# Rows of two experts picked by products of zeros and ones, spare products ahead of the ranks, and own buffers for the second pair of inverses

## The chip, the cores and the metric

The kernel runs on one core of one Trainium2 chip. The metric is the device time of one execution in microseconds. Most executions of a kernel lie close together; three runs of the kernel before went from 1340.12 to 1352.53 us. TensorE's clock is granted at one of two levels, 1.2 or 2.4 GHz; the profile gives the mean of a stretch as a share of the upper one.

## The reference

Two layers on 512 tokens of 1024 numbers, all in float32. Layer 0 mixes tokens with windowed attention, layer 1 with a bidirectional gated DeltaNet; each ends with a mixture of 32 experts.

```python
def hierarchical_moe(h, w_group, b_group, w_expert, b_expert, w_gate, w_up, w_down):
    ...
    g_prob, g_idx = lax.top_k(jax.nn.softmax(g_logits, axis=-1), 1)
    ...
    e_prob, e_idx = lax.top_k(jax.nn.softmax(e_sel, axis=-1), TOP_K)
    gate = g_prob * e_prob / jnp.sum(e_prob, axis=-1, keepdims=True)
    ...
    hid = jax.nn.silu(jnp.einsum('td,edf->tef', t, w_gate)) * jnp.einsum('td,edf->tef', t, w_up)
    hid = hid * combine[..., None].astype(hid.dtype)
    return jnp.einsum('tef,efd->td', hid, w_down).reshape(B, S, D)
```

Each token goes to one of four groups of eight experts and there to two experts. In the DeltaNet, every chunk of 64 tokens needs the solution of a triangular system with ones on the diagonal, for eight heads and two directions:

```python
    kb = k * beta[..., None]
    L = jnp.where(strict, jnp.einsum('bhnid,bhnjd->bhnij', kb, k) * decay, 0.0)
    a_mat = L + jnp.eye(C, dtype=L.dtype)
    ...
    sol = lax.linalg.triangular_solve(a_mat, rhs, left_side=True, lower=True, unit_diagonal=True)
```

## The kernel before, in words

The program writes every engine's instruction order out by hand and joins them with semaphores. An engine executes its list in order, so an instruction that waits holds up all behind it; the same holds for the DMAs that SP issues.

*Experts (functions `moe_*`, both layers).* The normalised rows `hn` (four tiles of 128 tokens) are stored to `h_rows` in HBM by POOL. TensorE computes the router's logits (`route_pe`, L358). VectorE chooses group and experts (`first_max`, L1102 to L1107) and gives the one-hots `oh[:, k]` of first and second choice. TensorE sums them to ranks (L979 to L988); VectorE compares each token's rank with the slot numbers (`at_slot`, L1138, eight operations), and TensorE turns these into a list of 64 row numbers per expert (L991), which VectorE converts to `idx_i` (L1144). POOL then gathers each expert's rows from `h_rows` (L882, four buffers), TensorE turns them (`turn`, L998), ScalarE copies them to `xgt` (`take`, L1075), TensorE multiplies with gate and up weights (L1006; its semaphore is `up`), ScalarE and VectorE form the hidden rows, TensorE multiplies with the down weights (L1015), VectorE copies the result (L1167), and POOL scatters it to HBM (L889).

*Weights.* Each expert has 2 MB of gate and up weights and 1 MB of down weights, all loaded by SP (`load_gate_up`, L2148, and `load_down`, L2154). Gate and up weights have seven homes: parts of `ring` and `arena`, and `ht`, `hn` and `x`. Experts 0 to 6 go in as soon as their homes are free; expert 5 goes to `hn`, after `hn` has been stored and turned (`kept_rows`, L2164), and is the last of these in SP's list. From expert 7 on, the load of expert e waits for `up` of the expert that had the home before.

*Inverses (functions `inverse_*`).* For each of two halves of the heads, four chunks of 128 tokens (the kernel's own chunk, one triangle of a 128x128 matrix for each direction) are inverted, in two pairs one after the other (p even, then p odd; `first` is p even). A chunk of a pair is a `slot`. At each level l from 1 to 6 (`TOP`), TensorE makes the product `y` of the level's part `lm` and the inverse so far `r` (`by_side`, L1547), VectorE forms `w_low` from it, TensorE makes a second product `un` with the turned inverse `st_low`, and VectorE updates `r` and `s_low` (L2069, L2073). TensorE turns `s_low` (L1554) and ScalarE copies it to `st_low` (L1770). POOL masks `lm` for the next level (L1872). At the top level POOL sums the diagonal blocks in `lm` (`top_pool`), ScalarE and VectorE copy the parts to `s_buf` (L1781, L2080), and `last_m` turns the whole inverse (L1524). A chunk's seeds (`st` and `r` of level 1) come from `first_m` on TensorE and `first_st_r` on VectorE (L2027 to L2031). For the second pair both stand behind the whole of the first pair, and `last_m` of the first pair stands between the level 1 products `y` and `un` of the second.

Of the kernel before, what the change touches and what calls it, by code (L numbers as in the profile page):

```python
# [39 lines left out]
AHEAD = 4  # L40
SLOT = (2 * KC * F) + FC * D
# [3 lines left out]
def build(nc, ap, out):  # L45
    ctx = ExitStack()
    with ctx:
# [756 lines left out]
        entries = cut(at_y, 2, TT, 2 * EXPERTS)  # L804
        key = cut(at_hidden, TT, EXPERTS)
# [12 lines left out]
        PER = dict(most=1, stored=16 * TT, routed=TT, logits=TT, pool_c=1, dve=2, exp_g=1, exp_e=1, onehots=1,  # L818
# [15 lines left out]
        def rows_in(l, e):  # L834

            return 16 * (EXPERTS // AHEAD * l + e // AHEAD + 1)

# [32 lines left out]
        def moe_pool(pool, l, o):  # L870
# [23 lines left out]
            for e in range(AHEAD):  # L894
                gather(e)
            for e in range(EXPERTS):
                if e + AHEAD < EXPERTS:
                    gather(e + AHEAD)
# [76 lines left out]

        def moe_pe(pe, l):
            pe.wait_ge(s["onehots"], 1 + l * PER["onehots"])
# [42 lines left out]

            def turn(e):
                pe.wait_ge(xg_full[e % AHEAD], rows_in(l, e))
                if e:
                    pe.wait_ge(s["xgt"], e + l * PER["xgt"])
# [10 lines left out]
            def body(e):  # L1035
# [4 lines left out]
                if e < EXPERTS - 1:  # L1040
# [19 lines left out]
            turn(0)  # L1060
# [5 lines left out]
        def moe_act(act, l):  # L1066
# [27 lines left out]
        def moe_dve(dve, l, o):  # L1094
# [177 lines left out]
        def sides_of(v):  # L1272
            return flat_view(v)[:, 0:HH * HB].rearrange("p (h n) -> p h n", h=HH)

        w_low, st_low = [sides_of(v) for v in w_buf], [sides_of(v) for v in st_buf]
        r_buf = ([sides_of(v) for v in r_even], r_odd)
# [290 lines left out]
        def inverse_pe(pe, p):  # L1567
# [5 lines left out]
            for l in range(1, LEVELS):  # L1573
                for slot in range(2):
                    pe.wait_ge(g["r"], at_level(p, l, slot))
                    if l < TOP:
                        pe.wait_ge(g["lm"], below_top(p, l, slot))
                    by_side(pe, 3 * slot, lm[slot] if l < TOP else lt_of(2 * p + slot), r_buf[l % 2][slot],
                            across=l == TOP).then_inc(g["y"], 1)
                if first and l == 1:  # L1580
# [8 lines left out]
                for slot in range(2):  # L1589
# [162 lines left out]
        def inverse_act(act, p):  # L1752
# [4 lines left out]
            for l in range(1, LEVELS):  # L1757
                if l < TOP:
                    for slot in range(2):
# [3 lines left out]
                        act.activation(flat(r_buf[(l + 1) % 2][slot]), flat(r_buf[l % 2][slot]), ACT.Copy,  # L1763
# [3 lines left out]
                for slot in range(2):  # L1767
                    if l >= 2:
                        act.wait_ge(g["t"], at_level(p, l - 1, slot))
                        act.copy(flat(st_low[slot]), bank[3 * slot + 2][:, 0:HH * HB]).then_inc(g["se"], 1)  # L1770
                    elif not first:
                        last_m_act(act, p - 1, slot)
                if l < TOP:
                    for slot in range(2):
                        act.activation(flat(s_low[slot]), flat(r_buf[l % 2][slot]), ACT.Copy,
                                       scale=move[:, l:l + 1]).then_inc(g["rb"], 1)
                else:
                    for slot in range(2):
                        act.wait_ge(g["top"], 2 * p + slot + 1)
                        for side in SIDES:  # L1780
                            last = act.copy(s_buf[slot][side, :, side], lm[slot][side, :, :])  # L1781
# [65 lines left out]
        def top_pool(pool, o, p, slot):  # L1847

            pool.wait_ge(g["y"], at_level(p, TOP - 1, slot))
            pool.wait_ge(g["r"], at_level(p, TOP, slot))  # L1850
            o.step(pool.tensor_tensor(lm[slot], r_buf[TOP % 2][slot], by_head_side(unit), ALU.subtract))
            pool.wait_ge(g["sn"], at_level(p, TOP - 1, slot))
            pool.tensor_tensor(lm[slot], lm[slot], s_low[slot], ALU.add).then_inc(g["top"], 1)

        def inverse_pool(pool, o, p):
# [7 lines left out]
            for l in range(1, TOP):  # L1863
                for slot in range(2):
                    n = 2 * p + slot
                    if l == 1:
                        pool.wait_ge(g["lt_side"], n + 1)
                        if p:
                            pool.wait_ge(g["top_kept"], 2 * (p - 1) + slot + 1)
                    else:  # L1870
                        pool.wait_ge(g["y"], at_level(p, l - 1, slot))
                    pool.tensor_tensor(lm[slot], lt_side_of(n), by_head_side(level[l]), ALU.mult).then_inc(g["lm"], 1)  # L1872
# [3 lines left out]
                if first and l == 3:  # L1876
                    select_pool(pool, 2 * p + 3)
            for slot in range(2):
# [144 lines left out]
        def first_st_r(dve, o, n, b):  # L2023
            dve.wait_ge(g["lt_side"], n + 1)
            if n % 4 >= 2:
                dve.wait_ge(g["un"], at_level(n // 2 - 1, TOP, n % 2))
            dve.tensor_tensor(st_low[n % 2], lt_side_of(n), by_head_side(seed), ALU.mult)  # L2027
            dve.wait_ge(g["m1"], n + 1)
            o.step(dve.tensor_tensor(r_odd[n % 2], sides_in(bank[b]), by_head_side(seed), ALU.mult))
# [388 lines left out]
```

## Time and profile before

| | us |
|---|---|
| median of three runs | 1347.16 (1340.12 to 1352.53) |
| the profiled execution's own time | 1347.07 |
| its span, first to last instruction | 1345.5 |
| PE busy in the span | 1166.3 (87%) |
| DVE / ACT / POOL busy | 538.2 / 393.7 / 367.9 |
| mean granted TensorE clock | 0.928 |
| moved by DMA | 278.84 MB, a mean of 207 GB/s |

Times inside the trace count from the span's start. PE is TensorE's matmul, PEld its weight load, DVE is VectorE, ACT ScalarE, POOL GpSimd, SPq the queue of DMAs that SP issues. An f32 product appears as two instructions, a transpose as one. Busy time on PE contains pipelined, overlapping instructions, so the spacing of many in a row is the better price of one. DMA share is the mean busy share of 16 DMA engines.

### The profile page before, as it was taken

What the parts mean: (1) busy time and instruction counts of PE and PEld (TensorE: products, weight loads), DVE (VectorE), ACT (ScalarE), POOL (GpSimd) and SP (SyncE); (2) the same over time, 40 slices, a digit from 0 to 9 for tenths busy, and PEclk for the clock granted to TensorE, in tenths of its full rate; (3) what the DMA queues carried; (4) which work ended last, traced back from release to release, by engine and by line L of the source; (5) the groups of instructions that cost most, each with busy time, mean ns of one, the idle gap of its engine ahead of it and who ended that gap; (6) DMA issues with size and microseconds to landing.
All of it is one profiled execution on the core that took longest, in us unless ns stands there. A gap on an engine that the chain in (4) does not pass through costs nothing.

```text
span 1345.5 us, 21991 instructions
## 1 busy us (share of the span) xinstructions
PE 1166.3 (87%) x8965; PEld 846.5 (63%) x8965; DVE 538.2 (40%) x1202; ACT 393.7 (29%) x868; POOL 367.9 (27%) x416
## 2 busy tenths in 40 slices
PE   5979999769999884789789999789999589999882
PEld 4856778645555442668478887588888555555441
DVE  4555863411111113555565455664464401111113
ACT  3425650111111111254355354553441111111100
POOL 1322001022222221046534257534210112222210
PEclk9989999779999998789899999889999689999887
DMA  7121016889999998211000111000447889999996
GB/s 229 63 69 63 1 71 264 342 300 389 376 384 391 372 394 321 102 63 63 1 3 2 64 63 63 2 3 2 158 169 298 359 292 380 386 393 379 383 390 242
DMA packets 68117, 278.84 MB, mean 207 GB/s; under 512 B 17068, under 2 KB 17164, under 8 KB 43440
## 3 DMA queue, kind: packets, MB, share of 16 engines
q1 hardware_dynamic: 56480, 255.89, 50.1%
q0 software_dynamic: 11392, 21.00, 4.7%
q8 instruction: 73, 1.20, 0.4%
q10 hardware_dynamic: 144, 0.52, 0.1%
q14 instruction: 28, 0.23, 0.1%
HBM read 266.88 MB, written 27.26 MB: 219 GB/s over the span
## 4 chain that ended last, share of the span: by engine, by line
PE 64%; DMA 13%; DVE 10%; SPq 6%; ACT 4%; issue 2%; POOL 1%; DVEq 0%; POOLq 0%; ACTq 0%
PE bank L1006 12%; PE bank L142 8%; PE bank L144 8%; PE bank L143 8%; PE bank L1015 5%; DMA hn<-in_moe_w_up 5%; SPq L2148 4%; PE bank L1519 4%; PE bank L998 3%; PE bank L1547 3%; DMA x<-in_moe_w_up 3%; DMA ht<-in_moe_w_up 2%; PE bank L504 2%; PE bank L485 2%; PE bank L280 1%
## 5 line engine op out<-in xcount | busy, mean ns | idle before, releaser
L889 POOL DMA_INDIRECT y_rows<-arena,idx_i x64 | 64.6, 1009 | 352.3 <-DVE arena L1167 352.3
L1171 DVE TENSOR_TENSOR arena<-arena,bank 128x128 f32<-128x128 f32 x64 | 18.4, 288 | 278.1 <-ACT arena L1082 278.1
L1082 ACT ACTIVATE arena<-bank 128x128 f32<-128x128 f32 x64 | 17.7, 277 | 370.7 <-PE bank L1006 226.9
L144 PE MATMUL bank<-ring_r,ht_r 128*128 128x512 f32 x288 | 113.8, 395 | 0.0
L1006 PE MATMUL bank<-ring,arena 128*64 128x256 f32 x832 | 102.5, 398 | 7.0 <-DMA ring<-in_moe_w_up 6.0
L1167 DVE COPY arena<-bank 128x512 f32<-128x512 f32 x64 | 44.3, 692 | 144.2 <-PE bank L1015 144.2
L142 PE MATMUL bank<-ring_r,arena_r 128*128 128x512 f32 (+1 forms) x228 | 92.4, 405 | 9.0 <-DVE ring_r L166 5.5
L143 PE MATMUL bank<-ring_r,arena_r 128*128 128x512 f32 x224 | 88.7, 396 | 0.0
L998 PEld LDWEIGHTS bank<-ident,arena 64*128 64x128 f32 x512 | 61.3, 201 | 42.9 <-issue 25.1
L998 PE MATMUL bank<-ident,arena 64*128 64x64 f32 x512 | 70.1, 278 | 17.4 <-DMA arena<-h_rows,idx_i 17.4
L1006 PEld LDWEIGHTS bank<-ring,arena 128*64 128x64 f32 x832 | 58.0, 137 | 42.7 <-DMA ring<-in_moe_w_up 6.7
L143 PE MATMUL bank<-ht_r,ring_r 128*128 128x512 f32 (+1 forms) x224 | 81.8, 365 | 0.0
L882 POOL DMA_INDIRECT arena<-h_rows,idx_i x64 | 61.0, 953 | 67.0 <-DVE idx_i L1144 39.8
L1944 DVE SCALAR_TENSOR_TENSOR arena<-bank,arena 128x511 f32<-128x511 f32 (+1 forms) x72 | 54.0, 750 | 51.1 <-ACT arena L1653 49.4
L1547 PE MATMUL bank<-arena 64*64 64x64 f32 x1408 | 57.2, 236 | 16.6 <-DVE arena L2031 12.8
L1547 PEld LDWEIGHTS bank<-arena 64*64 64x64 f32 x1408 | 50.9, 148 | 25.1 <-DVE arena L2031 14.1
L144 PEld LDWEIGHTS bank<-ring_r,ht_r 128*128 128x128 f32 x288 | 54.9, 191 | 11.9
L1075 ACT COPY arena<-bank 128x512 f32<-128x512 f32 x64 | 37.4, 585 | 82.5 <-PE bank L998 82.5
L142 PE MATMUL bank<-ring_r 128*128 128x512 f32 (+1 forms) x144 | 56.6, 393 | 4.2 <-DVE ht_r L300 2.2
L166 POOL TENSOR_TENSOR ring_r<-ring,ring_r 128x1024 fp32r<-128x1024 f32 x24 | 57.0, 2400 | 2.6 <-ACT ring_r L160 2.6
L280 PE MATMUL bank<-ident,hn 128*128 128x128 f32 x192 | 29.1, 301 | 32.7 <-DVE hn L270 30.6
L142 PEld LDWEIGHTS bank<-ring_r,arena_r 128*128 128x128 f32 (+1 forms) x228 | 43.6, 191 | 20.7 <-ACT arena_r L287 5.0
(316 smaller groups left out, 2391.5 us busy)
## 6 DMA issues: line engine op xcount, KB each, us to landing
ring<-in_moe_w_gate SPq DMA_DIRECT2D x26, 1024.0 KB
ring<-in_moe_w_up SPq DMA_DIRECT2D x26, 1024.0 KB
arena<-in_moe_w_down SPq DMA_DIRECT2D x24, 1024.0 KB
ring<-in_moe_w_down SPq DMA_DIRECT2D x24, 1024.0 KB
ring<-in_gdn_w_in SPq DMA_DIRECT2D x8, 2048.0 KB, 8.3
arena<-in_moe_w_gate SPq DMA_DIRECT2D x10, 1024.0 KB
arena<-in_moe_w_up SPq DMA_DIRECT2D x10, 1024.0 KB
ht<-in_moe_w_gate SPq DMA_DIRECT2D x10, 1024.0 KB
```

What stands on the lines that cost most here:

```text
L142: pe.matmul(dst, a[0], b[0], start=start, stop=False)
L143: pe.matmul(dst, a[0], b[1], start=False, stop=False)
L144: return pe.matmul(dst, a[1], b[0], start=False, stop=stop)
L166: eng.tensor_tensor(panel(n, False, True)[:, c, :], panel(n)[:, c, :], panel(n, True, True)[:, c, :].bitcast(F32), ALU.subtract).then_inc( ...
L882: pool.indirect_dma_start(out=rows_of(e), out_offset=None, in_=h_rows[l], in_offset=bass.IndirectOffsetOnAxis(ap=idx_i[0:SLOTS, 0, e:e + 1 ...
L889: pool.indirect_dma_start(out=y_rows[l], out_offset=bass.IndirectOffsetOnAxis(ap=idx_i[:, 1, e:e + 1], axis=0), in_=y_out[:, e % RING, :], ...
L998: last = pe.transpose(bank[0][:, c * SLOTS:(c + 1) * SLOTS], rows_of(e)[:, c::KC], ident[at, at])
L1006: last = pe.matmul(bank[1][m * SLOTS:(m + 1) * SLOTS, 0:2 * P].rearrange("p (w n) -> p w n", w=2), xgt[:, i, c * SLOTS:(c + 1) * SLOTS], w ...
L1015: last = pe.matmul(bank[3][half * SLOTS:(half + 1) * SLOTS, :], hidden_t[:, i, m * SLOTS:(m + 1) * SLOTS], d[:, m, half * HALF:(half + 1) ...
L1519: last = pe.matmul(bank[b][:, h * P:(h + 1) * P], lhs(h), rhs(h), start=True, stop=True)
L1547: last = pe.matmul(bank[b][to, h * HB:(h + 1) * HB], lhs[side, h, to] if across else lhs[side, h, :], rhs[side, h, :], start=True, stop=True)
L1944: last = dve.scalar_tensor_tensor(out=acc, in0=bank[U % 4][:, of], scalar=tap(k, unit), in1=acc, op0=ALU.mult, op1=ALU.add)
```

## The change

*Routing.* Experts 0 and 1 (`EARLY = 2`) no longer have their rows gathered. VectorE multiplies `at_slot` with the one-hots of these two experts for both choices and adds the results: `picked` holds, for each token, a one in the slot that it takes. TensorE multiplies `hn` with it (`pick_rows`, 8 parts of the model width by 4 token tiles), which gives the turned rows of both experts at once in banks 0 and 5, and ScalarE takes each expert's half in two copies. The gathers start with expert 2; `rows_in` counts accordingly. As `hn` is read by these products, the load of expert 5's weights into it now waits for them. Six products with the router's weights, whose result nobody reads, stand on TensorE ahead of the ranks.

*Inverses.* The second pair's `st`, `r` of level 1 and the top-level sum have own buffers (second halves of buffers that were half used). `first_m` of the second pair follows the first pair's top product `y`, in banks 6 and 7; `first_st_r` follows on VectorE ahead of the top level's copies; the level 1 masks of the second pair stand on POOL ahead of the top sums; `last_m` of the first pair moves behind the product `un` of level 1.

```diff
         def rows_in(l, e):
-            return 16 * (EXPERTS // AHEAD * l + e // AHEAD + 1)
+            made = e % AHEAD < EARLY
+            return 16 * ((EXPERTS // AHEAD - made) * l + e // AHEAD + 1 - made)
...
-                if e >= AHEAD:
+                if e >= EARLY + AHEAD:
                     pool.wait_ge(s["turned"], e - AHEAD + 1 + l * PER["turned"])
...
-            for e in range(AHEAD):
+            for e in range(EARLY, EARLY + AHEAD):
                 gather(e)
...
         def moe_pe(pe, l):
+            for _ in range(6):
+                pe.matmul(bank[3][:, 0:KC * (GROUPS + EXPERTS)], ones[:, :], router[:, l].rearrange("p c n -> p (c n)"),
+                          start=True, stop=True)
             pe.wait_ge(s["onehots"], 1 + l * PER["onehots"])
...
+            def pick_rows():
+                pe.wait_ge(s["picked"], 1 + l * PER["picked"])
+                for c in range(KC):
+                    for t in range(TT):
+                        last = pe.matmul(pick_bank(c)[:, c % 4 * P:(c % 4 + 1) * P], hn[:, t, c::KC],
+                                         picked[:, t, :], start=t == 0, stop=t == TT - 1)
+                last.then_inc(s["turned"], EARLY)
...
-                if e < EXPERTS - 1:
+                if EARLY <= e + 1 < EXPERTS:
                     turn(e + 1)
...
-            turn(0)
+            pick_rows()
...
             def take(e):
                 act.wait_ge(s["turned"], e + 1 + l * PER["turned"])
-                act.copy(xgt[:, e % RING, :], bank[0][:, :]).then_inc(s["xgt"], 1)
+                if e < EARLY:
+                    for c in (0, 4):
+                        part = pick_bank(c)[:, :].rearrange("p (c e n) -> p c e n", c=4, e=EARLY)[:, :, e, :]
+                        last = act.copy(xgt[:, e % RING, c * SLOTS:(c + 4) * SLOTS].rearrange("p (c n) -> p c n", c=4),
+                                        part)
+                else:
+                    last = act.copy(xgt[:, e % RING, :], bank[0][:, :])
+                last.then_inc(s["xgt"], 1)
...
+            dve.wait_ge(s["placed"], (l + 1) * PER["placed"])
+            for k in range(2):
+                last = dve.tensor_tensor(picks[k].rearrange("p t (e n) -> p t e n", e=EARLY),
+                                         at_slot[:, k, :, 0:SLOTS].unsqueeze(2).to_broadcast([P, TT, EARLY, SLOTS]),
+                                         oh[:, k, :, 0:EARLY].unsqueeze(3).to_broadcast([P, TT, EARLY, SLOTS]),
+                                         ALU.mult)
+            o.step(last)
+            dve.tensor_tensor(picks[0], picks[0], picks[1], ALU.add).then_inc(s["picked"], 1)
...
# inverse_pe
+                if first and l == TOP:
+                    pe.wait_ge(g["lt"], 2 * p + 4)
+                    first_m(pe, 2 * p + 2, 6)
+                    pe.wait_ge(g["a"], 2 * p + 4)
+                    first_m(pe, 2 * p + 3, 7)
...
-                    elif not first:
-                        last_m(pe, p - 1, slot)
                 for slot in range(2):
                     pe.wait_ge(g["wc"], at_level(p, l, slot))
...
-                    by_side(pe, 3 * slot + 1, st_low[slot], w_low[slot]).then_inc(g["un"], 1)
-            for slot in range(2):
-                if first:
-                    first_m(pe, 2 * p + 2 + slot, 3 * slot + 2)
-                else:
+                    by_side(pe, 3 * slot + 1, st_of[p % 2][slot], w_low[slot]).then_inc(g["un"], 1)
+                if l == 1 and not first:
+                    for slot in range(2):
+                        last_m(pe, p - 1, slot)
+            if not first:
+                for slot in range(2):
                     last_m(pe, p, slot)
...
# first_st_r
             dve.wait_ge(g["lt_side"], n + 1)
-            if n % 4 >= 2:
-                dve.wait_ge(g["un"], at_level(n // 2 - 1, TOP, n % 2))
...
# inverse_dve
+                if first and l == TOP:
+                    first_st_r(dve, o, third, 6)
+                    first_st_r(dve, o, fourth, 7)
...
-            if first:
-                for slot in range(2):
-                    first_st_r(dve, o, 2 * p + 2 + slot, 3 * slot + 2)
...
# moe_sync
-            kept_rows = [(s["stored"], 16 * TT * (l + 1)), (tp["turned"], 2 * TT * (TPN[2 * l + 1] + 1))]
+            kept_rows = [(s["stored"], 16 * TT * (l + 1)), (s["turned"], EXPERTS * l + EARLY)]
```

## Rows read from the trace of the kernel before

**Rows 1.** The page: GB/s in 40 slices, and the chain's shares by engine.

```profile
GB/s 229 63 69 63 1 71 264 342 300 389 376 384 391 372 394 321 102 63 63 1 3 2 64 63 63 2 3 2 158 169 298 359 292 380 386 393 379 383 390 242
...
PE 64%; DMA 13%; DVE 10%; SPq 6%; ACT 4%; issue 2%; POOL 1%; DVEq 0%; POOLq 0%; ACTq 0%
```

**Rows 2.** The chain through the routing: start us, duration us, what, line, count.

```profile
253.71 3.28 PE bank L358 x16
...
262.88 0.80 PE bank L979 x2
...
264.80 1.72 PE bank L986 x8
...
267.86 3.69 PE bank L991 x16
...
272.91 7.56 DMA arena<-h_rows,idx_i
...
281.75 0.59 ACT arena L1075
...
282.48 6.52 PE bank L1006 x32
...
290.79 3.85 PE bank L1006 x32
...
1052.61 3.44 PE bank L358 x16
```

**Rows 3.** The timeline, VectorE: start, busy us, engine, line, operation, operands.

```profile
267.52 1.66 DVE L1138 TENSOR_SCALAR arena<-arena 128x128 f32<-128x128 f32 x8
...
875.09 0.69 DVE L2013 TENSOR_TENSOR ring<-ring 128x512 f32<-128x512 f32 x1
```

**Rows 4.** The timeline, SP's queue: loads of experts 5 and 7, then 7.

```profile
260.36 0.33 SPq L2148 DMA_DIRECT2D hn<-in_moe_w_gate  x1
...
289.03 0.33 SPq L2148 DMA_DIRECT2D arena<-in_moe_w_gate  x1
...
1087.64 0.33 SPq L2148 DMA_DIRECT2D arena<-in_moe_w_gate  x1
```

**Rows 5.** Windows: busy us of five engines; last three: clock, DMA share, GB/s.

```profile
280.00:284.00 4.00, 2.67 (x16) 2.00 (x18) 0.00 (x0) 1.87 (x2) 0.94 (x1) 0.50 0.81 226
284.00:288.00 4.00, 4.00 (x21) 2.37 (x20) 0.00 (x0) 0.00 (x0) 0.00 (x0) 0.50 0.12 37
288.00:292.00 4.00, 3.49 (x29) 2.43 (x27) 0.58 (x2) 0.86 (x2) 0.00 (x0) 0.97 0.46 137
```

**Rows 6.** Windows in which the granted clock changes, same columns.

```profile
254.00:256.00 2.00, 2.00 (x12) 2.00 (x11) 0.00 (x0) 0.00 (x0) 0.00 (x0) 0.52 0.98 330
...
731.00:732.00 1.00, 1.00 (x6) 1.00 (x6) 0.00 (x0) 0.40 (x1) 0.48 (x1) 0.52 0.00 0
```

**Rows 7.** The chain elsewhere: f32 products of 512 columns, then of 128.

```profile
669.11 3.71 PE bank L1533 x4
...
727.74 10.14 PE bank L1519 x72
...
740.70 1.14 PE bank L1519 x8
...
744.76 2.93 PE bank L1519 x24
```

**Rows 8.** Between the pairs of inverses: VectorE's timeline, then the chain's TensorE.

```profile
694.49 0.68 DVE L2020 TENSOR_TENSOR ring<-bank,ring 128x512 f32<-128x512 f32 x1
...
696.28 1.75 DVE L2080 COPY arena<-bank 64x256 f32<-64x256 f32 x4 [0.45 <-PE bank L1547]
...
700.91 0.95 DVE L2031 TENSOR_TENSOR arena<-arena 128x256 f32<-128x256 f32 x1
...
703.03 1.90 PE bank L1524 x8
704.93 3.44 PE bank L1547 x64
```

More of the change, by code:

```diff
@@ L40 @@
 AHEAD = 4
+EARLY = 2
 SLOT = (2 * KC * F) + FC * D
@@ L804, in build @@
         entries = cut(at_y, 2, TT, 2 * EXPERTS)
+        picks = [cut(at_y + (1 + k) * HALF, TT, EARLY * SLOTS) for k in range(2)]
+        picked = picks[0]
         key = cut(at_hidden, TT, EXPERTS)
@@ L817, in build @@
         late_step = [sem(f"late_step{l}") for l in range(2)]
-        PER = dict(most=1, stored=16 * TT, routed=TT, logits=TT, pool_c=1, dve=2, exp_g=1, exp_e=1, onehots=1,
+        PER = dict(picked=1, most=1, stored=16 * TT, routed=TT, logits=TT, pool_c=1, dve=2, exp_g=1, exp_e=1, onehots=1,
                    ranks=1, pos=1, placed=2 * TT, lists=1, idx=1, combined=TT)
@@ L1270, in build, with sides_of, r_of @@
         s_buf, st_buf = [[gl.take(HH, P) for _ in range(2)] for _ in range(2)]
[L1272 to L1276, printed above, removed]
+        def sides_of(v, part=0):
+            return flat_view(v)[:, part * HH * HB:(part + 1) * HH * HB].rearrange("p (h n) -> p h n", h=HH)
+        w_low, top_sum = [[sides_of(v, part) for v in w_buf] for part in range(2)]
+        st_of = [[sides_of(v, part) for v in st_buf] for part in range(2)]
+        r_one = [r_odd, [sides_of(v, 1) for v in r_even]]
+        def r_of(p, l):
+            return r_one[p % 2] if l % 2 else [sides_of(v) for v in r_even]
         rhs_in, solved, q_part, e_own = w_buf, r_even, st_buf, st_buf
@@ L1769, in inverse_act @@
                         act.wait_ge(g["t"], at_level(p, l - 1, slot))
-                        act.copy(flat(st_low[slot]), bank[3 * slot + 2][:, 0:HH * HB]).then_inc(g["se"], 1)
-                    elif not first:
-                        last_m_act(act, p - 1, slot)
+                        act.copy(flat(st_of[p % 2][slot]), bank[3 * slot + 2][:, 0:HH * HB]).then_inc(g["se"], 1)
                 if l < TOP:
                     for slot in range(2):
-                        act.activation(flat(s_low[slot]), flat(r_buf[l % 2][slot]), ACT.Copy,
+                        act.activation(flat(s_low[slot]), flat(r_of(p, l)[slot]), ACT.Copy,
                                        scale=move[:, l:l + 1]).then_inc(g["rb"], 1)
+                    if l == 1 and not first:
+                        for slot in range(2):
+                            last_m_act(act, p - 1, slot)
                 else:
@@ L1780, in inverse_act @@
                         for side in SIDES:
-                            last = act.copy(s_buf[slot][side, :, side], lm[slot][side, :, :])
+                            last = act.copy(s_buf[slot][side, :, side], top_sum[slot][side, :, :])
                         last.then_inc(g["top_kept"], 1)
@@ L1847, in top_pool, with mask_pool @@
         def top_pool(pool, o, p, slot):
-            pool.wait_ge(g["y"], at_level(p, TOP - 1, slot))
             pool.wait_ge(g["r"], at_level(p, TOP, slot))
-            o.step(pool.tensor_tensor(lm[slot], r_buf[TOP % 2][slot], by_head_side(unit), ALU.subtract))
+            if p:
+                pool.wait_ge(g["top_kept"], 2 * (p - 1) + slot + 1)
+            o.step(pool.tensor_tensor(top_sum[slot], r_of(p, TOP)[slot], by_head_side(unit), ALU.subtract))
             pool.wait_ge(g["sn"], at_level(p, TOP - 1, slot))
-            pool.tensor_tensor(lm[slot], lm[slot], s_low[slot], ALU.add).then_inc(g["top"], 1)
+            pool.tensor_tensor(top_sum[slot], top_sum[slot], s_low[slot], ALU.add).then_inc(g["top"], 1)
+        def mask_pool(pool, p, l, slot):
+            n = 2 * p + slot
+            if l == 1:
+                pool.wait_ge(g["lt_side"], n + 1)
+                if p:
+                    pool.wait_ge(g["y"], at_level(p - 1, TOP - 1, slot))
+            else:
+                pool.wait_ge(g["y"], at_level(p, l - 1, slot))
+            pool.tensor_tensor(lm[slot], lt_side_of(n), by_head_side(level[l]), ALU.mult).then_inc(g["lm"], 1)
         def inverse_pool(pool, o, p):
@@ L1862, in inverse_pool @@
                 select_pool(pool, 2 * p + 1)
-            for l in range(1, TOP):
+            for l in range(1 if first else 2, TOP):
                 for slot in range(2):
[L1865 to L1872, printed above, removed]
+                    mask_pool(pool, p, l, slot)
                 if first and l == 1:
@@ L1877, in inverse_pool @@
                     select_pool(pool, 2 * p + 3)
+            if first:
+                for slot in range(2):
+                    mask_pool(pool, p + 1, 1, slot)
             for slot in range(2):
@@ L2067, in inverse_dve @@
                         dve.wait_ge(g["ra"], below_top(p, l, slot))
-                        r = flat(r_buf[(l + 1) % 2][slot])
+                        r = flat(r_of(p, l + 1)[slot])
                         dve.scalar_tensor_tensor(out=r, in0=bank[3 * slot + 1][:, low], scalar=move[:, l:l + 1], in1=r,
```

22 lines of the change are left out of this document (12 added, 10 removed).

## The prediction

> **What bounds the kernel now.** I read the page first: its chain that ended last is 64% TensorE and 13% DMA, but a mean over the span hides that the two expert stages end on DMA. There the slices run flat at 372 to 394 GB/s [rows 1]. One expert's 3.1 MB of weights at 390 GB/s take 8.1 us, and TensorE's cadence per expert is shorter (its 32 gate-and-up instructions take 3.85 us at full clock [rows 2], and they are the longest part). So once the weight stream runs without a break, its last byte sets the end of the stage, and the stage gains only what the stream gains before that.
>
> Next I read the SP queue's timeline and DMA by window. Buffers for experts 0 to 6 are filled ahead of time; expert 7's load waits for `up` of expert 0 and is issued at 289.03 [rows 4]. The DMA share is 0.81, 0.12 and 0.46 in the three 4 us windows from 280 to 292 [rows 5]: 0.76 + 3.52 + 2.16 = 6.4 us of idle engines. That hole is what a shorter routing step can win in layer 0, and no more. Layer 1 repeats the pattern, with the load at 1087.64 [rows 4].
>
> Then the chain through the routing, to see what makes `up` of expert 0 late. The router's products end at 256.99, the one-hots come at 262.88, the slot products (L991) run 267.86 to 271.55, a gather takes 7.56 us from 272.91, its rows are turned and copied by 281.75, and the first expert runs from 282.48 in 6.52 us, against 3.85 for the second [rows 2]. TensorE's clock is behind the difference: it was granted in full until 254, after a wait on VectorE it fell to half (a mean of 0.52 from 254 to 256), and the routing runs at 1.2 GHz [rows 6].
>
> **Routing, step by step.** *Spare products.* Six f32 products of 288 columns, 12 instructions, stand between 256.99 and 262.88, where TensorE now waits for VectorE. A 512-column instruction at 1.2 GHz took 3.71 / 4 = 0.93 us [rows 7], so one spare takes 0.52 us at 1.2 GHz and 0.26 at 2.4. From a restart at 727.74, dense f32 products brought the clock back within 731 to 732 at a mean of 0.52, so at about 731.96, after 4.2 us [rows 6, 7]. The same here: eight spares by 261.2, four more at full clock by 262.2, before the one-hots; they cost nothing. Without a rise they run to 263.3 and hold the ranks up by 0.4 us a layer. With it, the products from 262.88 to 266.52 halve, and all that hangs on them comes 1.8 us earlier.
>
> *New work on VectorE.* Two multiplications and one addition of 128x512 f32 follow the eight comparisons, which end at 269.18; 0.69 us each [rows 3] makes 2.1 us. With the ranks 1.8 us earlier the comparisons end at 267.4, so `picked` is there at 269.5. Behind them on VectorE wait `most` and the index conversion. Their data come from L991, which itself lasts until 269.8 if the clock has fallen again (266.05 + 3.69), so the indices lose nothing. The gathers behind them (experts 2 to 5 now, two fewer per layer; later ones still wait on POOL for a buffer that is turned four experts before) are needed a whole expert later than the first was.
>
> *The pick.* 32 products, 64 instructions of 128x128 against 128 columns. The nearest rows are the scan's: 24 take 2.93 us and 8 take 1.14, so (2.93 - 1.14) / 16 = 0.112 us each at 2.4 GHz [rows 7], 0.224 at 1.2; 64 cost 7.2 or 14.3 us. Which clock? Between the ranks' end at 264.7 and the pick TensorE waits for VectorE twice, for 1.3 us (to 266.05, the first comparison) and, at full clock, 1.6 us (from 267.9), and it was after such a wait that the clock fell at 254. So I let the pick start at 1.2 GHz at 269.8 and rise after 4.2 us: 18.8 instructions in 4.2 us, 45.2 in 5.1 us, done at 279.1. Bounds: all at 2.4 GHz 276.7 (start 269.5); all at 1.2 GHz after a rank stage without gain 271.6 + 14.3 = 285.9.
>
> *Copies and first expert.* ScalarE makes two smaller copies where one took 0.59 us [rows 2]; between 0.6 and 1.2 us, I take 0.9. With 0.15 to start and 3.85 at full clock, `up` of expert 0 comes at 284.0.
>
> *The moved load.* The diff lets expert 5's weights into `hn` only after the pick, since the pick reads `hn`. Before, that load was issued at 260.36 [rows 4], deep in a full queue. Now its 2.1 MB start at 279.1 and take 5.4 us at 390 GB/s, until 284.5. Behind it on SP's queue stands only expert 7's load, which waits for `up` (284.0) anyway. So the stream goes on to expert 7 at 284.5, not 289.03: **4.5 us** in layer 0. This is the real limit of the change: not the first expert but the late `hn` load. It would cost something from a pick that ends after 289.0 - 5.4 = 283.6. In layer 1 the router's products end 799.06 us later (1056.05 [rows 2]), the pick ends at 1078.2, the load at 1083.6, against 1087.64: **4.1 us**. Routing: 8.6 us.
>
> **Inverses.** Before, VectorE writes the second pair's seeds only after the first pair's last product has been read, since they share buffers. The top-level copies run from 696.28 for 1.75 us, then eight seed operations to 701.86; TensorE turns the old result (8 in 1.90 us, 0.24 each, twice the price at 2.4 GHz) and runs the level 1 and level 2 products, 3.44 us, to 708.37 [rows 8]. Afterwards VectorE goes on without that wait. From 695.17, where the last `make_a` ends, come the top level's two negations (half the columns of the 0.69 us operation of [rows 3] each: 0.75 is an estimate), 3.8 of seeds, 1.75 of copies and 0.4 for the first level 1 difference: 701.9. The level 1 product then starts at 701.9 in place of 704.93; the turn now stands behind it, still ahead of level 2. At 1.2 GHz 1.72 + 1.90 + 1.72 ends at 707.2, a gain of 1.1 us; with everything at half of that, 704.6, a gain of 3.8. TensorE's only work ahead of it is still the first level 1 products, a stretch with waits, so the low clock is the nearer case and I go below the middle: 2.0 us. The pattern occurs twice (both halves of the heads): **4.0 us**. New waits here (TensorE's seed products on `a`, with the top level's turn queued behind them) end at 695.17 and are covered by VectorE's work until 701.5. A loss I exclude: no operation is added. The level 1 masks on POOL come early; their cover is POOL's idle time before the top level.
>
> Sum: 1347.07 (the profiled execution's own time, 0.09 under the median of the runs) - 8.6 - 4.0 = **1334.5 us**.
>
> **Rivals.** *A, the spares buy nothing:* the clock is down at the ranks, and the pick starts at 271.6 and ends at 280.9. Each layer gains 1.8 less: 1347.1 - 5.0 - 4.0 = 1338.1. For it speaks that the clock stayed low through dense small products from 267.86 to 271.55; against it the size of the spares. The Trainium skill has a rule for this side (TensorE: Matmul & The Clock Gate, HAM oscillation): groups of matmuls parted by waits keep restarting at half rate. The fall inside 254 to 256 agrees. By the rule the time would be that of A, by the row of the rise the forecast.
>
> *B, the clock stays up throughout:* the pick ends at 276.7. The load of `hn` would then allow 7.0 us in layer 0 and 6.5 in layer 1, but the hole gives only 6.4 less the start of a transfer. 6.2 + 5.8, with the inverses at 3.5 each: 1328.1. Against it stand two waits of over 1 us.
>
> *C, slower:* place, the pick and the first expert; mechanism, TensorE stays at 1.2 GHz through both. The pick ends at 285.9, `up` of expert 0 at 285.9 + 1.05 + 6.52 = 293.5, expert 7's load 4.4 us later than now, in layer 1 4.9. With the inverses' 4.0 us: 1352.4. The routing turns from gain to loss at a pick end of 283.6. Against it: dense f32 products did lift the clock [rows 6, 7].
>
> *D, the routing gain is hidden anyway:* the stream makes up for the hole later, or the end is set elsewhere. Then only the inverses count: 1343. Against it: the flat GB/s line [rows 1].
>
> **How the numbers follow.** Forecast 0.43 (its own range 1331 to 1338), A 0.22, B 0.18, C 0.07, D 0.10. About 1% is what a measurement here can tell from no change, so faster means under 1333.7: all of B, half of the forecast, a little of A: 0.42. Slower than 1360.6 takes C with more besides: 0.04. The rest is 0.54. The range from 1327 to 1345 leaves out C, a part of D and the far end of B.
>
> **What would show it.** Right: a granted clock of 1.0 at the ranks; a pick of about 9 us in both layers ending about 279; the `hn` loads issued at its end and expert 7's load about 5 us after; DMA idle under 3 us there; the level 2 products of the second pair some 2 us closer to the top level. Wrong: the clock at 0.5 through the pick, an `hn` load that ends after `up` of expert 0 by more than a microsecond, or a DMA share under 1 later in the stage, which would mean that the stream does not carry the gain to the end.

## The result, and the profile after

The kernel after takes 1340.09 us (median of 20 runs, 1335.86 to 1343.83), the kernel before 1346.22 (20 runs beside them): ratio 0.9961, 95% interval 0.9949 to 0.9973, some 5 us less. The forecast was 12.7 us less. The time lies inside the range, but the gain is less than half of what the sum said. The profiled execution after took 1339.73 us (span 1338.1), the one before 1347.07 (span 1345.5); the two spans differ by 7.4.

The chain through the routing of the kernel after, layer 0 (start us, us, what), answers to [rows 2]:

```profile
262.64 0.49 PE bank L989 x2
...
263.72 0.91 PE bank L996 x8
...
265.63 1.67 DVE arena L1162 x8
267.32 1.31 DVE arena L1166 x2
268.65 0.70 DVE arena L1171
...
269.39 15.56 PE bank L1035 x64
...
285.04 0.66 ACT arena L1095 x2
...
285.83 3.86 PE bank L1016 x32
```

Up to 269.39 it goes as forecast: ranks done at 264.63 in place of 266.52, `picked` at 269.35 (forecast 269.5). Then the pick takes 15.56 us where 9.3 were forecast. Windows of the same stretch, columns as in [rows 5]:

```profile
260.00:262.00 2.00, 1.71 (x6) 0.96 (x4) 1.77 (x7) 0.00 (x0) 0.00 (x0) 0.85 1.03 436
262.00:264.00 2.00, 1.36 (x12) 1.36 (x13) 1.29 (x5) 0.20 (x1) 0.00 (x0) 1.00 0.99 418
...
272.00:274.00 2.00, 2.00 (x10) 2.00 (x10) 0.16 (x1) 0.00 (x0) 1.48 (x2) 0.50 1.02 426
...
276.00:278.00 2.00, 2.00 (x10) 2.00 (x10) 0.00 (x0) 0.00 (x0) 0.00 (x0) 1.00 0.36 98
278.00:280.00 2.00, 2.00 (x10) 2.00 (x10) 0.00 (x0) 0.00 (x0) 0.00 (x0) 1.00 0.01 2
280.00:284.00 4.00, 4.00 (x18) 4.00 (x18) 0.00 (x0) 0.00 (x0) 0.00 (x0) 1.00 0.00 0
```

The spares lift the clock in 260 to 262 as forecast; it is down at the pick and up again by 276, also as forecast. But a window of 2 us holds ten pick instructions at a clock of 0.50, and ten at 1.00. (A window also counts the instructions that cross its edges: 4 us hold 18, so 2 us more hold 8 more, 0.25 us each, as in 15.56 / 64 = 0.243.) TensorE's clock is not what they wait for. Meanwhile the DMA engines stand idle from 278 to 284.

SP's queue after: the load of `hn`, expert 7's load, the read-back of the rows (which ends an expert stage), layer 0 and then layer 1; it answers to [rows 4]:

```profile
285.02 0.33 SPq L2194 DMA_DIRECT2D hn<-in_moe_w_gate  x1
...
289.70 0.33 SPq L2194 DMA_DIRECT2D arena<-in_moe_w_gate  x1
...
528.48 3.83 SPq L1272 DMA_DIRECT2D arena<-y_rows  x8
...
1079.64 0.33 SPq L2194 DMA_DIRECT2D hn<-in_moe_w_gate  x1
...
1084.32 0.33 SPq L2194 DMA_DIRECT2D arena<-in_moe_w_gate  x1
...
1319.81 3.90 SPq L1257 DMA_DIRECT2D arena<-y_rows  x8
```

and the two read-backs before:

```profile
529.48 3.81 SPq L1240 DMA_DIRECT2D arena<-y_rows  x8
...
1326.36 3.80 SPq L1225 DMA_DIRECT2D arena<-y_rows  x8
```

Expert 7's load goes out at 289.70 (forecast 284.5, before 289.03). In layer 1 it stands 3.3 us earlier, but the router there had ended 4.7 us earlier (1051.28 against 1056.03): routing lost 0.9 us in layer 0 and 1.4 in layer 1. Behind that load the stage is shorter than before, 238.78 us to the read-back against 240.45, and 235.49 against 238.72. This, 1.7 and 3.2 us, had no term in the sum.

TensorE's timeline between the pairs of inverses, first half of the heads, then second:

```profile
701.96 1.97 PE L1583 MATMUL bank<-arena 64*64 64x64 f32 x32 [1.43 <-DVE arena L2100]
703.86 1.97 PE L1560 MATMUL bank<-ident,arena 128*128 128x128 f32 x8
705.76 1.97 PE L1583 MATMUL bank<-arena 64*64 64x64 f32 x32
...
890.35 1.15 PE L1583 MATMUL bank<-arena 64*64 64x64 f32 x32 [1.43 <-DVE arena L2100]
891.43 1.09 PE L1560 MATMUL bank<-ident,arena 128*128 128x128 f32 x8
892.45 1.15 PE L1583 MATMUL bank<-arena 64*64 64x64 f32 x32
```

The level 1 product starts at 701.96 (forecast 701.9), but at half the clock; in the second half the clock stays up. From the first pair's turn of level 4 to the first of the last turns it was 37.34 and 36.54 us before and is 37.22 and 34.63 after: a gain of 0.12 and 1.91.

So the 7.4 us of the two profiles are: 2.55 from the routers' ends to the read-backs (-0.9 - 1.4 + 1.7 + 3.2), 2.03 in the inverses, 1.47 in layer 1's router products, where the clock happened to be up (1.95 us in place of 3.42), and 1.35 of small pieces ahead of and behind these.

### The profile page after: what moved, and what is told of

It is laid out like the page before. It is cut to its first block, busy times and chain, and to the rows that moved or that the text cites. A ratio compares the mean times of both kernels' runs of the same rounds, so it can differ in the third digit from the quotient of the medians.

```text
span 1338.1 us, 22229 instructions
## 1 busy us (share of the span) xinstructions
PE 1184.4 (89%) x9085; PEld 865.1 (65%) x9085; DVE 543.4 (41%) x1208; ACT 393.6 (29%) x872; POOL 364.9 (27%) x412
## 4 chain that ended last, share of the span: by engine, by line
PE 68%; DVE 11%; DMA 10%; ACT 4%; SPq 3%; issue 2%; POOL 1%; DVEq 0%; POOLq 0%; ACTq 0%
PE bank L1016 13%; PE bank L143 8%; PE bank L145 8%; PE bank L144 8%; PE bank L1025 6%; DMA hn<-in_moe_w_up 5%; PE bank L1555 4%; PE bank L1008 3%; PE bank L1583 3%; DMA x<-in_moe_w_up 2%; PE bank L1035 2%; PE bank L505 2%; DMA ring<-in_gdn_w_in 2%; SPq L2194 2%; PE bank L486 2%
## 5 line engine op out<-in xcount | busy, mean ns | idle before, releaser
L886 POOL DMA_INDIRECT arena<-h_rows,idx_i x60 | 57.2, 954 | 257.7 <-PE bank L1008 205.2
L1008 PEld LDWEIGHTS bank<-ident,arena 64*128 64x128 f32 x480 | 57.5, 201 | 24.3 <-issue 24.3
L1008 PE MATMUL bank<-ident,arena 64*128 64x64 f32 x480 | 65.6, 277 | 0.0
L161 ACT CAST ring_r<-ring 128x1024 fp32r<-128x1024 f32 x52 | 52.0, 1046 | 9.3 <-DMA ring<-in_gdn_w_in 6.0
```

What stands on the lines that cost most here:

```text
L886: pool.indirect_dma_start(out=rows_of(e), out_offset=None, in_=h_rows[l], in_offset=bass.IndirectOffsetOnAxis(ap=idx_i[0:SLOTS, 0, e:e + 1 ...
L1008: last = pe.transpose(bank[0][:, c * SLOTS:(c + 1) * SLOTS], rows_of(e)[:, c::KC], ident[at, at])
```

## The experiments

This table, worked out from each profile's timelines, carries most verdicts: us from the router's end to the issue of expert 7's load, from there to the read-back, and the sum of all four. It leaves out what varies ahead of the router. There is one profile of each kernel; nine of them make the same transfers in these stages, and from load to read-back they spread over 2.4 us in layer 0 (237.26 to 239.65) and 1.5 in layer 1.

```
kernel             to load, l0  l1     to read-back, l0  l1    sum
before                 32.05  31.61       240.45  238.72     542.8
after                  32.97  33.04       238.78  235.49     540.3
route_only             32.97  32.95       239.64  235.26     540.8
inverse_only           31.86  30.52       240.78  237.89     541.1
contig                 27.36  27.33       239.02  234.96     528.7
stride2                27.37  27.68       239.11  235.97     530.1
stride4                32.62  34.10       238.17  235.73     540.6
contig_no_spares       28.23  28.14       237.26  235.27     528.9
contig_inv_hold        27.00  26.96       237.51  236.36     527.8
contig_pick_hold       24.83  24.83       237.81  235.95     523.4
contig_both_hold       24.83  24.83       239.65  236.44     525.8
contig_gathers2        27.39  27.34       240.51  236.96     532.2
contig_gathers4        27.02  27.44       242.00  239.67     536.1
```

**The two parts alone.** `route_only` and `inverse_only` are the kernel before with one part of the diff each.

> The kernel before with the routing part alone (picked rows, spares, moved load). Theory S (the pick's 64 instructions cost 0.243 us each, twice my price, so the first expert's rows come no earlier than by the gather): routing gains nothing; expert 7's load is issued 0.7 us later than before in layer 0 and 3 us earlier in layer 1, of which 4.7 come from ahead of the router; 1344 to 1348 us, within 2 us of before. Rival G (the routing does gain something that the issue times do not show, from 8 fewer gathers or a better fed weight stream): 3 us or more under before.

> The kernel before with the inverses' part alone. Theory S: it carries most of the measured gain: 2 us from the inverses themselves (0.1 in the first half of the heads, where the clock fell at 701.5, 1.9 in the second), perhaps 1.5 from a scan that starts at another phase of the clock; 1342 to 1344.5 us. Rival G: 2 us and no more, about 1344.5, with the rest of the measured gain in the routing.

Measured: 1344.63 us, ratio 0.9987 (0.9969 to 1.0005), and 1343.40 us, 0.9984 (0.9964 to 1.0003). Neither differs from before by more than its interval, and the times alone decide between no theories. The table does: with the routing part the load goes out 0.9 and 1.3 us later, as expected, but the stage behind it is 0.8 and 3.5 us shorter, so rival G saw something real. In `inverse_only` the stretch of the inverses is 36.15 and 37.26 us, a gain of 1.2 and a loss of 0.7, not the 0.1 and 1.9 that were expected: which half gains, and how much, differs between executions.

**The pick's price.** Only the address pattern of the stationary operand changes, and with it the order in which the weights of experts 0 and 1 lie in their buffers (shortened).

```diff
-    last = pe.matmul(pick_bank(c)[...], hn[:, t, c::KC], picked[:, t, :], ...)
+    last = pe.matmul(pick_bank(c)[...], hn[:, t, c * P:(c + 1) * P], picked[:, t, :], ...)
-    part = "e (p c) f -> e p (c f)"
+    part = "e (c p) f -> e p c f" if e < EARLY else "e (p c) f -> e p c f"
```

> The kernel after, with the pick's stationary operand in one piece: columns c*128 to c*128+127 of a token's row in place of every eighth column, and the gate and up weights of experts 0 and 1 loaded in the matching order of rows (pieces of 1 KB). Theory S (the strided read of the stationary operand sets the pick's price): an instruction costs 0.112 us at full clock and about 0.22 at half; the pick takes 7 to 10 us in place of 15.6 in layer 0 and ends near 279, the load of hn goes out there, expert 7's load about 5 us later (near 284.5, before 289.0); with my other terms 1331 to 1335 us, some 6 us under the kernel after. Rival M (the moving side or the accumulation over four token tiles in one bank costs it): the pick stays at 15.5 us and the time at 1340.

> The kernel after, with 64 moving columns a product in place of 128: the rows of expert 1 are left out of the pick (that expert works on old contents). Theory S: an instruction still costs 0.24 us and the pick 15.5 us, since only the stationary side counts. Rival M (columns): about half, 8 us.

`contig`: 1328.74 us, ratio 0.9877 (0.9854 to 0.9900), 2 us below the range that theory S named. Its pick on TensorE's timeline, the load of `hn` and expert 7's load on SP's:

```profile
268.39 9.95 PE L1035 MATMUL bank<-arena,hn 128*128 128x128 f32 x64 [1.43 <-DVE arena L1171]
```

```profile
278.42 0.33 SPq L2194 DMA_DIRECT2D hn<-in_moe_w_gate  x1
...
283.10 0.33 SPq L2194 DMA_DIRECT2D arena<-in_moe_w_gate  x1
```

and windows of the pick alone (PE and its weight loads) at either level of the clock:

```profile
269.00:270.00 1.00, 1.00 (x6) 1.00 (x6) 0.50 0.99 418
269.00:272.00 3.00, 3.00 (x16) 3.00 (x16) 0.50 1.02 429
...
275.00:276.00 1.00, 1.00 (x11) 1.00 (x11) 1.00 0.91 230
275.00:278.00 3.00, 3.00 (x29) 3.00 (x29) 1.00 0.39 103
```

Two us more hold 10 instructions more at half the clock and 18 more at full: 0.20 and 0.111 us each, near the prices of the prediction. (The 0.097 us that an expectation below names for adjacent columns is too low: it comes from a count with the edges in it.) In `half_columns` the price stays at 15.51 / 64 = 0.242 us with half the moving columns, at a clock of 0.50 throughout. Only its pick is read: the rows of expert 1 that it leaves out send the second layer through its passes for overfull experts, and the whole execution takes 7516.59 us.

```profile
269.53 15.51 PE L1035 MATMUL bank<-arena,hn 128*128 128x64 f32 x64 [1.43 <-DVE arena L1171]
```

So neither the moving side nor the accumulation costs it, and rival M falls. The groups of weight loads say the same, of after and then of `contig`:

```profile
L1035 PEld LDWEIGHTS bank<-arena,hn 128*128 128x128 f32 x128 | 30.8, 336 | 1.3 <-DVE arena L1171 1.3
```

```profile
L1035 PEld LDWEIGHTS bank<-arena,hn 128*128 128x128 f32 x128 | 19.4, 245 | 1.6 <-DVE arena L1171 1.6
```

**How far apart may columns lie?** The same kernel, with the columns of a stationary operand 2 or 4 apart (against `contig`, shortened):

```diff
+    at = c // STEP_OF * P * STEP_OF
+    hn[:, t, at:at + P * STEP_OF][:, c % STEP_OF::STEP_OF]
-    part = "e (c p) f -> e p c f"
+    part = "e (q p r) f -> e p q r f"      # r = STEP_OF
```

> The kernel with the pick's stationary operand in one piece, but read at every second column of a stretch of 256 (the gate and up weights of experts 0 and 1 loaded in that order). Theory W (what counts is how far apart two columns lie; every eighth cost 0.243 us an instruction, adjacent ones 0.097 at full clock): at every second column the price is still that of adjacent ones, the pick takes 10 us. Theory X (any step between columns has the full price): 15.6 us. Between them, say 12 us: the price grows with the step. The Trainium skill (Advanced Engine Details and Errata, SBUF Cachelines) has a rule that leads to theory W: reads that hit a line of 16 bytes at least twice run at full speed, and every second f32 column does.

> The same at every fourth column of a stretch of 512. Theory W leaves open on which side every fourth column falls: 10 us, or 15.6 us as for every eighth. If the price grows with the step: about 12 us. By the same rule of the Trainium skill (Advanced Engine Details and Errata, SBUF Cachelines) every fourth f32 column is a new line of 16 bytes each time, and the pick would take 15.6 us.

Measured 1331.66 us, ratio 0.9895 (0.9866 to 0.9923), and 1339.30 us, 0.9940 (0.9915 to 0.9965). The picks of `stride2` and of `stride4`:

```profile
269.24 9.95 PE L1040 MATMUL bank<-arena,hn 128*128 128x128 f32 x64 [1.01 <-DVE arena L1176]
```

```profile
266.71 15.20 PE L1040 MATMUL bank<-arena,hn 128*128 128x128 f32 x64 [1.43 <-DVE arena L1176]
```

Every second column costs what adjacent ones do, every fourth (16 bytes apart) nearly what every eighth does: a step, not a slope. `stride4` also speaks against the changed weight order as the cause: its weights of experts 0 and 1 lie in another order than those of after too (pieces of 4 KB, where `contig` has 1 KB), and its sum is that of after (540.6 and 540.3).

**The gathers.** The pick spares two gathers a layer. Here they are put back, or four put in, at the tail of the stage, on top of `contig` (the main lines):

```diff
+EXTRA = 2          # 4
-                if e + EARLY + AHEAD < EXPERTS:
+                if e + EARLY + AHEAD < EXPERTS + EXTRA:
                     gather(e + EARLY + AHEAD)      # rows of expert e % EXPERTS
```

> The kernel with the pick's stationary operand in one piece, and the two gathers a layer that the change took away put back at the place where the kernel before had its last two: the rows of experts 0 and 1 are gathered once more into buffers that nobody reads any more. Theory Q (the gathers share the DMA engines with the weight stream, so four gathers fewer shorten the expert stages; this is a term that my sum lacked): from expert 7's load to the read-back of the rows it is 240.6 us in layer 0 and 238.3 in layer 1 again, in place of 238.7 and 235.6; 4 to 5 us more in all, 1332 to 1334. Rival T (by their bytes alone: 0.57 MB at 390 GB/s): 0.7 us a layer, about 1330. Rival O (the shorter stages come from the order of POOL's queue or from the earlier rows): no change, 1328.7.

> The same with four more gathers a layer in place of two. Theory Q: twice the price, 242.5 us and 241 us from expert 7's load to the read-back, 1337 to 1339. Rival T: about 1331.5. Rival O: 1328.7.

Measured 1332.40 us, ratio 0.9924 (0.9894 to 0.9954), and 1338.19 us, 0.9943 (0.9921 to 0.9964). From load to read-back layer 0 takes 239.02, 240.51 and 242.00 us with 0, 2 and 4 more, layer 1 234.96, 236.96 and 239.67. The DMA part of the page, for gathered rows (packets, MB, share of the engines), of before and of after:

```profile
q0 software_dynamic: 11392, 21.00, 4.7%
```

```profile
q0 software_dynamic: 11072, 20.43, 4.5%
```

By their bytes four gathers are worth 0.57 MB / 390 GB/s = 1.5 us. The stages pay 3.5 for the first four (two a layer), 7.7 for eight. With two more a layer the intervals of the ratios still overlap with that of `contig`; with four they do not.

What comes late is the weights. In the stage of layer 0 TensorE's last gate and up products wait for their load in all three kernels (`contig`, then with 2 and 4 more):

```profile
506.69 3.84 PE L1016 MATMUL bank<-hn,arena 128*64 128x256 f32 x32 [0.85 <-DMA hn<-in_moe_w_up]
...
506.54 3.85 PE L1021 MATMUL bank<-hn,arena 128*64 128x256 f32 x32 [0.85 <-DMA hn<-in_moe_w_up]
...
509.67 3.84 PE L1021 MATMUL bank<-hn,arena 128*64 128x256 f32 x32 [1.91 <-DMA hn<-in_moe_w_up]
```

They start 223.6, 225.1 and 226.2 us behind expert 7's load, and 222.5, 224.5 and 227.2 in layer 1, which is nearly all of the delay. So T falls, O falls, and Q holds, at 3.5 us rather than the 4 to 5 expected. Over all profiles the stretch is 240.6 and 237.9 us on average in the three kernels with the gathers of before and 238.6 and 235.7 in the nine with two fewer: 4.2 us together. With the spread of single profiles given above, these are sizes and not exact prices. Why a gather costs more than its bytes was not tried.

**The spare products**, on top of `contig`. `contig_no_spares` leaves the six out:

> The kernel with the pick's stationary operand in one piece, without the six spare products ahead of the ranks. Theory S (the spares lift the clock for the ranks, as forecast): the ranks take 3.6 us in place of 2.0 and end 1.8 us later, the pick starts near 270.5 and ends near 280.5, expert 7's load goes out 1.8 us later in each layer where the clock has fallen at the router: 1331 to 1333 us against 1328.7 with the spares. Rival A (they buy nothing that reaches the end): 1328 to 1330 us.

1332.68 us, ratio 0.9921 (0.9900 to 0.9943): slower than `contig` by 0.4%, with intervals that touch. Expert 7's load goes out 0.87 and 0.81 us later, half of what was expected: the ranks are late by 1.8, but the pick follows the slot products without a wait, gets the full clock sooner and takes 9.1 us in place of 10.0. Its group in 250 to 290 (busy us, mean ns, idle before):

```profile
L1035 PE MATMUL bank<-arena,hn 128*128 128x128 f32 x64 | 9.1, 314 | 0.0
```

The four times (1331.22 to 1334.99) lie above those of `contig` (1328.66 to 1330.32) and in the range of theory S, but the sums (528.9 and 528.7) do not show these 1.7 us: whether they reach the end is not settled.

Two more spares in each of TensorE's two waits ahead of the pick (`contig_pick_hold`), in its waits within level 1 of the second pair's inverses (`contig_inv_hold`), or in both places (shortened):

```diff
+            spare(2)                     # behind the ranks; again ahead of pick_rows()
+                    if l == 1 and not first:
+                        for _ in range(2):
+                            pe.matmul(bank[6][:, 0:KC * (GROUPS + EXPERTS)], ones[:, :], router[...], ...)
```

> The kernel with the pick's stationary operand in one piece, and two more spare products in each of TensorE's two waits between ranks and pick (1.3 and 1.4 us). Theory S: the clock stays at 1.0 to the pick, which takes 64 x 0.1 = 6.2 to 7.2 us in place of 10.0 and ends near 276; the load of hn follows, the idle time of the DMA engines (2.8 us in 276 to 280) closes; 2 to 3 us a layer, 1323 to 1326. Rival L (the weight stream has no hole left to fill, or the first expert's gate weights come in time only so): 1328 to 1329.

> The kernel with the pick's stationary operand in one piece, and two spare products (128x288) behind each of the two level 1 products of the second pair of chunks, in TensorE's waits of 1.31 and 1.43 us. Theory S (the fall of the clock in those waits eats the inverses' gain): un(level 1), the turn of the old result and the level 2 products run at full clock in both halves, 1.1 us each in place of 1.9; from the turn of level 3 of the first pair to the last turn of the second it is 34.6 us in both halves in place of 37.2; 5 us less, 1322 to 1325. Rival V (VectorE's seeds set the end of the stage): the stage shrinks by less than 1 us in each half, 1327 to 1329.

> Both sets of spare products of the two kernels beside it. If they add: 1317 to 1321 us. If the one takes from the other, or the end of the stages is set elsewhere: 1323 to 1328.

`contig_pick_hold`: 1326.75 us, ratio 0.9875 (0.9855 to 0.9895), just above the expected range. Its pick, at a clock of 1.00 throughout:

```profile
269.33 7.41 PE L1039 MATMUL bank<-arena,hn 128*128 128x128 f32 x64 [0.40 <-DVE arena L1176]
```

The load goes out 2.5 us earlier in each layer, as expected; its sum is 5.3 us under that of `contig`, but by the ratios the two can't be told apart.

`contig_inv_hold`: 1330.21 us, ratio 0.9878 (0.9842 to 0.9914), outside both forecasts. TensorE's timeline, first half of the heads:

```profile
686.29 1.15 PE L1590 MATMUL bank<-ident,arena 64*64 64x64 f32 x32
...
701.33 1.15 PE L1583 MATMUL bank<-arena 64*64 64x64 f32 x32 [0.26 <-DVE arena L2104]
702.41 1.09 PE L1560 MATMUL bank<-ident,arena 128*128 128x128 f32 x8
703.44 1.15 PE L1583 MATMUL bank<-arena 64*64 64x64 f32 x32
...
720.92 0.66 PE L1560 MATMUL bank<-ident,arena 128*128 128x128 f32 x4 [0.49 <-DVE arena L2134]
```

From 686.29 to 720.92 is 34.63 us, and 34.62 in the second half, against 37.16 and 37.22 in `contig`: the expected 34.6, and rival V falls (the turn that these start from is that of level 4; the expectation calls it level 3). Yet the median says nothing of the 5 us. The kernel's four runs lie between 1322.4 and 1335.4, and the profiled one, the slowest, had lost its time before: its first router ends at 263.11 in place of 255.74. Windows of `contig` and of `contig_inv_hold` in the attention, which no edit touches:

```profile
120.00:140.00 20.00, 19.37 (x134) 14.80 (x135) 16.69 (x50) 12.87 (x37) 1.02 (x2) 0.91 0.06 22
```

```profile
120.00:140.00 20.00, 19.18 (x100) 14.81 (x100) 13.01 (x41) 9.81 (x29) 1.25 (x3) 0.66 0.07 27
```

There the granted clock was 0.66 in the one execution and 0.91 in the other. Such phases, set ahead of all that was edited, move the time of an execution by as much as the inverses are worth.

`contig_both_hold`: 1323.50 us, ratio 0.9842 (0.9820 to 0.9863), in the second forecast's range (1323 to 1328), and faster than before and after by more than the intervals; the interval overlaps with that of `contig`. In its profile both effects are there in full (34.63 us in both halves of the heads, loads 24.83 us behind the router's ends), but the stages behind the loads are longer by 0.6 and 1.5 us than in `contig`, within the spread of such stages. That the two add in the time is not shown.

## Why the prediction was wrong, point by point

*The step that failed: the price of a pick instruction.* The prediction took 0.112 us at 2.4 GHz and 0.224 at 1.2 from the scan's rows [rows 7], because shape and type were the same, and let the clock set the pick's length. Measured: 0.243 us at either clock. The scan's stationary operands lie in one piece; the pick's are every eighth column of `hn`. With adjacent columns (`contig`) the same instruction costs 0.111 and 0.20 us, so the prices were near enough for rows in one piece and wrong for these. Both ends of the bounds that were set (276.7 and 285.9) came out of the same wrong price; the measured end, 284.95, lies inside only because the wide end assumed the low clock throughout. With it the pick ends behind the break-even of 283.6, and the routing's 8.6 us become a loss of 2.35 (0.92 and 1.43) up to expert 7's load. The Trainium skill has a rule that spoke against the price and was not weighed (Advanced Engine Details and Errata, SBUF Cachelines): at least two reads have to fall into one 16 byte line for full speed. The runs agree with it: 9.95 us at every second column, 15.20 at every fourth.

*A term that was missing: the gathers.* The prediction counted the two gathers a layer that go away only by what waits for them. In a stage whose end is set by DMA they are transfers too: 3.5 us when put back, 4.2 by the average over the profiles. In the profiled pair the stages gave back 4.9 us (1.7 and 3.2), more than the routing's loss of 2.35, although the step that the kernel was changed for got slower; the 0.7 to 1.4 us that go beyond the gathers stay within the spread of single profiles. So it is luck that the time lies inside the range: the routing came out 10.95 us worse than forecast and the inverses 2.0, and 4.9 us in stages that had no term, 1.47 of router products at the higher clock and 1.35 of small pieces brought part of it back.

*A term that was too large: the inverses, 4.0 us.* In the profiled pair they gave 0.12 + 1.91 = 2.0; in the profiles of `inverse_only` and `contig` it was +1.2 and -0.7, then +0.2 and -0.7. The start of the level 1 product was right to 0.1 us, in part by chance: counted from the turn of level 4, which came 0.46 us earlier than before (686.92 against 687.38), it is 15.04 us where the forecast implies 14.5. What decided was the clock behind it, for which the prediction allowed a gain between 1.1 and 3.8 us a half. The lower end was too high: with the clock down, the stretch takes 37.2 us, and before it took 37.34 and 36.54. With spares in the waits, both halves take 34.6 us, 2.7 and 1.9 less than before.

*What held.* The clock's rise during the spares and in the pick, and its fall between them (in `half_columns` it stayed at 0.50 through the whole pick); the ranks 1.9 us earlier; `picked` to 0.2 us; the two copies (0.66 us against 0.9); the first expert at full clock (3.86). The moved load of `hn` as the limit, in kind: in `contig` expert 7's load goes out at 283.10, as soon as `up` of expert 0 comes (279.23 + 3.84 = 283.07), and finds `hn`'s transfer still under way. By the bytes in the windows, taken in the order of issue, that one lasts from 279 to about 285 (an estimate), and the DMA share is 0.96 to 1.08 in each us from 281 to 288, without a hole. It ends some 29 us behind the router's end, where the forecast had 27.5: issued at 278.42, it moves 131 and 295 GB/s in 279 to 281 before it comes to 434, and this start had no term. That the stream carries an earlier load to the end holds as well: from after to `contig` the two loads go out 11.3 us earlier in all (66.0 and 54.7 us behind the routers' ends), the sum is 11.6 us smaller and the median 11.4 us lower.

*The rivals.* A (spares buy nothing): they do move the load, by 0.9 and 0.8 us, half of what the forecast had; the rest comes back in the pick. B did not occur; `contig_pick_hold`, in which the clock stays up throughout, shows what it would be with the right price: a pick of 7.4 us (the prediction had 7.2) and a load of `hn` at 276.82 (the prediction's pick ended at 276.7). C came near in the end of the pick, by another mechanism: its clock did rise, and so the first expert ran in 3.86 us and the loss was 0.7 us at 289.70, not 4.4. D (hidden anyway) fell with `contig`. Of the signs of being wrong that the prediction named, one came: after, `hn`'s load, issued at 285.02, ends by the bytes near 291.6 (an estimate made the same way), about 2 us behind `up` of expert 0 (289.69).

## What to carry to other kernels

A product's price is read from rows with the same addresses, not the same shape alone: look at the step between columns of the stationary operand before taking a duration (steps of the moving side were not tried), and if it is 16 bytes or more, change the layout of what is multiplied behind it; another order of the weights cost nothing that shows here (`stride4` against after). Adjacent columns and a step of 8 bytes were alike. Where DMA sets the end of a stage, count each transfer that an edit adds or takes away as time, gathers of rows at more than their bytes. And a gain behind a wait of TensorE is worth what the clock is at its end; a few spare products in the wait made it the same in both halves of the heads.

## What the runs showed of the hardware

A stationary operand of 128 f32 columns read 16 or 32 bytes apart costs 0.24 us an instruction (15.20 and 15.56 us for 64), at 1.2 and at 2.4 GHz alike, and at 32 bytes and 1.2 GHz also with 64 moving columns in place of 128. With adjacent columns it costs 0.111 us at full clock and 0.20 at half (`contig`), and 64 in a row at full clock take 7.41 us (`contig_pick_hold`); columns 8 bytes apart take what adjacent ones do (9.95 us for 64 in both). A gather of rows by an index list, 0.14 MB (0.57 MB / 4), lengthened a stage that waits for its weights by some 0.9 us (3.49 / 4), where its bytes at 390 GB/s are 0.37; single profiles of such a stage spread by more than that.
